# Expert biases of a mixture-of-experts layer: bf16 parts over three rows in place of f32r parts over 128 rows

**Profile.** How to read it: one execution, slowest core, us unless ns; L and a number is a source line. 1 busy time by engine, 2 the same in 40 slices (tenths; PEclk the granted TensorE clock), 3 DMA queues, 4 the chain that set the end, 5 groups by cost and what they waited for, 6 DMA issues and landing times.

```text
span 2514.8 us, 37386 instructions
## 1 busy us (share of the span) xinstructions
PE 2281.8 (91%) x10580; PEld 1678.2 (67%) x10581; DVE 1777.4 (71%) x3338; ACT 1408.2 (56%) x2086; POOL 301.1 (12%) x230
## 2 busy tenths in 40 slices
PE   7999998789898499999999999999999999999990
PEld 3544447567554287877777777877787787887770
DVE  0387785446334667787987889787979979778795
ACT  0268624555221155566766677666757767556672
POOL 0000932100010001110011011010101101011102
PEclk9999998799899599999999999999999999999995
DMA  4100002000203366786997889786979969778774
GB/s 167 67 5 34 1 1 118 0 1 1 93 0 146 112 207 211 230 295 220 356 319 238 282 287 343 259 294 221 362 237 312 356 219 340 263 224 293 225 287 157
DMA packets 79981, 489.28 MB, mean 195 GB/s; under 512 B 12019, under 2 KB 13299, under 8 KB 28691
## 3 DMA queue, kind: packets, MB, share of 16 engines
q1 hardware_dynamic: 66512, 450.06, 50.2%
q0 software_dynamic: 11440, 34.10, 6.1%
q10 hardware_dynamic: 1974, 4.43, 0.5%
HBM read 462.32 MB, written 33.69 MB: 197 GB/s over the span
## 4 chain that ended last, share of the span: by engine, by line
PE 67%; DVE 16%; issue 8%; ACT 3%; DVEq 3%; DMA 2%; ACTq 0%; POOL 0%; POOLq 0%; SPq 0%
DVE wlo L1601 8%; PE ps L795 8%; PE ps L794 8%; PE ps L793 8%; PE ps L535 7%; PE ps L790 6%; PE ps L791 6%; PE ps L546 5%; PE ps L714 4%; PE ps L814 3%; PE ps L696 2%; DVEq L381 2%; PE ps L677 1%; PE ps L684 1%; PE ps L564 1%
## 5 line engine op out<-in xcount | busy, mean ns | idle before, releaser
L1601 DVE TENSOR_TENSOR wlo<-raw,whi 128x1024 fp32r<-128x1024 f32 x776 | 931.3, 1220 | 192.6 <-ACT whi L1085 148.9
L1085 ACT ACTIVATE whi<-raw 128x1024 fp32r<-128x1024 f32 x776 | 818.2, 1060 | 376.5 <-PE ps L795 349.1
L795 PE MATMUL ps<-whi,xlo 128*128 128x512 f32 x1024 | 399.8, 390 | 0.0
L794 PE MATMUL ps<-wlo,xhi 128*128 128x512 f32 x1024 | 399.5, 390 | 0.0
L793 PE MATMUL ps<-whi,xhi 128*128 128x512 f32 x1024 | 399.2, 390 | 0.0
L795 PEld LDWEIGHTS ps<-whi,xlo 128*128 128x128 f32 x1024 | 192.6, 188 | 40.4
L794 PEld LDWEIGHTS ps<-wlo,xhi 128*128 128x128 f32 x1024 | 192.5, 188 | 40.5
L793 PEld LDWEIGHTS ps<-whi,xhi 128*128 128x128 f32 x1024 | 192.8, 188 | 38.2
L793 PE MATMUL ps<-whi,hhi 128*128 128x512 f32 x512 | 210.0, 410 | 0.0
L1815 POOL DMA_INDIRECT acc<-ysb,idx_cur x45 | 70.5, 1567 | 1108.7 <-DVE ysb L1650 626.8
L795 PE MATMUL ps<-whi,hlo 128*128 128x512 f32 x512 | 201.3, 393 | 0.0
(11 more groups left out here) (337 smaller groups left out, 3325.6 us busy)
## 6 DMA issues: line engine op xcount, KB each, us to landing
raw<-in_w_gu SPq DMA_DIRECT2D x260, 1024.0 KB, 5.4
raw<-in_w_dn SPq DMA_DIRECT2D x128, 1024.0 KB
xT<-in_xT SPq DMA_DIRECT2D x2, 2048.0 KB, 15.6
raw<-in_w_out SPq DMA_DIRECT2D x2, 2048.0 KB
h1all<-in_x SPq DMA_DIRECT2D x4, 1024.0 KB, 8.1
hext<-h1all SPq DMA_DIRECT2D x8, 512.0 KB, 11.8
acc<-accst SPq DMA_DIRECT2D x8, 512.0 KB, 2.6
fin<-acc SPq DMA_DIRECT2D x2, 2048.0 KB, 13.2
```

The costliest lines, as they stand in the source:

```text
L794: pe.matmul(bank_ap, hi, wlo[:, slot, col, :], start=False, stop=False)
L795: return pe.matmul(bank_ap, lo, whi[:, slot, col, :], start=False, stop=stop)
L1085: act.activation(whi[:, j % 2, 2 * g:2 * g + 2, :], raw[:, (j + 2) % 3, 2 * g:2 * g + 2, :], ACT.Copy)\
L1601: dve.tensor_tensor(wlo[:, j % 2, s, :], raw[:, (j + 2) % 3, s, :], whi[:, j % 2, s, :].bitcast(f32), ALU.subtract).then_inc(lo_done, 1)
```

**Starting point.**

- time, median of 3 runs: 2516.62 us (2515.53 to 2517.06)
- time of the profiled execution: 2516.62 us
- its span: 2514.8 us
- TensorE products busy: 2281.8 us (91%)
- TensorE weight loads busy: 1678.2 us (67%)
- VectorE busy: 1777.4 us (71%)
- ScalarE busy: 1408.2 us (56%)
- GpSimd busy: 301.1 us (12%)
- chain that ended last, by engine: PE 67%, DVE 16%, issue 8%

**Task.**

```python
def moe(x, w_router, b_router, w_gu, b_gu, w_down, b_down):
    logits = (xf @ w_router + b_router).astype(jnp.float32)
    top_v, top_e = lax.top_k(logits, TOP_EXPERTS)          # 4 of 32
    gates = jax.nn.softmax(top_v, axis=-1)
    ...
    def expert_block(args):
        e, tok, gt = args
        xb = xf[tok]
        gu = xb @ w_gu[e] + b_gu[e]                        # 1024 x 2048
        gate, up = gu[:, :D_EXPERT], gu[:, D_EXPERT:]
        gate = jnp.minimum(gate, SWIGLU_LIMIT)
        up = jnp.clip(up, -SWIGLU_LIMIT, SWIGLU_LIMIT)
        h = (up + 1.0) * gate * jax.nn.sigmoid(SWIGLU_ALPHA * gate)
        y = h @ w_down[e] + b_down[e]                      # 1024 x 1024
        return y * gt[:, None].astype(y.dtype)
```

**Change tried.** The three parts of the bias are rounded to bf16 in place of f32r, so that bpart, bias3 and brow are bf16, and brow has three rows. The bias product takes three rows of a bf16 matrix of ones: of cb, which is on chip already, for block 0, and of a new tail_ones (64 columns of ones, 64 of zeros) for the tail. The three roundings move from ScalarE to GpSimd, and the zeroing of brow and the casts of bias_ones are left out.

```diff
@@ -237,11 +237,11 @@
         ysb = at("ysb", X + 80.5, [P, 2, D])
         slots = at("slots", X + 88.5, [P, NT, 2 * P], bf16)
         slot_iota = at("slot_iota", 57.25, [P, CAP], bf16)
-        bias_ones = at("bias_ones", 58.25, [P, 2, P], f32r)
+        tail_ones = at("tail_ones", 57.75, [P, P], bf16)
         gu = at("gu", X + 92.5, [P, 2, 2, SLAB])
-        brow = at("brow", X + 134.5, [P, 2 * D], f32r)
+        brow = at("brow", X + 134.5, [3, 2 * D], bf16)
         bsrc = at("bsrc", X + 102, [NE, 2 * D])
-        bpart = at("bpart", X + 110, [NE, 3, 2 * D], f32r)
+        bpart = at("bpart", X + 110, [NE, 3, 2 * D], bf16)
         relv = at("relv", 62, [P, NT])
         act_tmp = at("act_tmp", 62.6, [P, 1])
         slot_n = at("slot_n", 62.05, [P, 2, 3])
@@ -259,7 +259,7 @@
 
         ps = [ctx.enter_context(nc.psum_tensor(f"ps{n}", [P, 512], f32)) for n in range(8)]
         hext = nc.dram_tensor("hext", [S, HROW], f32, kind="Internal").ap()
-        bias3 = nc.dram_tensor("bias3", [NE, 3, 2 * D], f32, kind="Internal").ap()
+        bias3 = nc.dram_tensor("bias3", [NE, 3, 2 * D], bf16, kind="Internal").ap()
         acc = nc.dram_tensor("acc", [S, D], f32, kind="Internal").ap()
 
         ident = consts[:, C_ID:C_ID + P]
@@ -359,7 +359,6 @@
         act_table = sem("act_table")
         sum_kept = sem("sum_kept")
         bias_all_in, bias_step, bias_out = sem("bias_all_in"), sem("bias_step"), sem("bias_out")
-        bias_rounded, brow_zero = sem("bias_rounded"), sem("brow_zero")
         tokens_in = sem("tokens_in")
         pool_passed = sem("pool_passed")
         xg_set, all_added = sem("xg_set"), sem("all_added")
@@ -467,8 +466,8 @@
             for t in range(NT):
                 sp.wait_ge(h1_done, t + 1)
                 sp.dma_start(hext[t * P:(t + 1) * P, 0:D], h1all[:, t, :]).then_inc(h_out, 16)
-            sp.wait_ge(bias_rounded, 3)
-            sp.dma_start(bias3, bpart[:, :, :].bitcast(f32)).then_inc(bias_out, 16)
+            sp.wait_ge(bias_step, 6)
+            sp.dma_start(bias3, bpart[:, :, :]).then_inc(bias_out, 16)
             sp.wait_ge(gates_done, 1)
             sp.dma_start(hext[:, D:HROW].rearrange("(t p) e -> p t e", p=P), gates[:, :, :]).then_inc(gate_out, 16)
             for t in range(NT):
@@ -821,7 +820,8 @@
                     bank_n, uses = gu_place(b, j, i, n1, blocks)
                     pe.wait_ge(gu_read[bank_n], since(uses))
                     pe.wait_ge(bgu_in, i * 16 + 16)
-                    pe.matmul(ps[bank_n][:, :], bias_ones[:, b, :], brow[:, j * SLAB:(j + 1) * SLAB], start=True, stop=False)
+                    ones = tail_ones[0:3, :] if b else cb[0:3, 0:P]
+                    pe.matmul(ps[bank_n][:, :], ones, brow[:, j * SLAB:(j + 1) * SLAB], start=True, stop=False)
                     for k in range(KT):
                         if k % 2 == 0 and b == blocks[0]:
                             if j == 0:
@@ -885,7 +885,7 @@
             pe.wait_ge(tokens_in, 1)
             for pair in range(4):
                 turn(xg, (1, 0), pair, (2, 1, 3, 2)[pair], first=pair == 1)
-            pe.wait_ge(tail_const, 6)
+            pe.wait_ge(tail_const, 5)
             with pe.Fori(0, n_items) as i:
                 b1, n1 = entry(1, i, 1), entry(2, i, MAX_ITEMS)
                 with pe.If(b1 > 0):
@@ -1054,9 +1054,6 @@
                     turned(t - 1)
                 if t > 1:
                     router_out(t - 2)
-                if 1 <= t <= 3:
-                    act.wait_ge(bias_step, t)
-                    act.activation(bpart[:, t - 1, :], bsrc[:, :], ACT.Copy).then_inc(bias_rounded, 1)
             turned(NT - 1)
             router_out(NT - 2)
             router_out(NT - 1)
@@ -1073,7 +1070,7 @@
 
             def biases(e):
 
-                act.dma_start(brow[0:3, :].bitcast(f32), bias3[bass.ds(e, 1), :, :].rearrange("o s c -> (o s) c")).then_inc(bgu_in, 16)
+                act.dma_start(brow[:, :], bias3[bass.ds(e, 1), :, :].rearrange("o s c -> (o s) c")).then_inc(bgu_in, 16)
 
             def take_hi(j, pieces, i=0):
 
@@ -1152,12 +1149,9 @@
 
             starts(act, y_done[0:1])
             act.activation(act_tmp[:, :], consts[:, C_COL:C_COL + 1], ACT.Silu).then_inc(act_table, 1)
-            for n in range(2):
-                act.activation(brow[:, n * D:(n + 1) * D], consts[:, 0:D], ACT.Copy, scale=0.0).then_inc(brow_zero, 1)
             act.wait_ge(act_table, 1)
-            act.wait_ge(brow_zero, 2)
             act.wait_ge(bias_out, 16)
-            act.dma_start(brow[0:3, :].bitcast(f32), bias3[0, :, :]).then_inc(bgu_in, 16)
+            act.dma_start(brow[:, :], bias3[0, :, :]).then_inc(bgu_in, 16)
             for b in range(NB):
                 act.wait_ge(out_of[b], len([1 for v in PLACE.values() if v[0] == b]))
             take_hi(0, range(4))
@@ -1698,9 +1692,8 @@
             for t in range(NT):
                 dve.tensor_scalar(slots[:, t, 0:CAP], slot_iota[:, :], relv[:, t:t + 1], None, ALU.is_equal)\
                    .then_inc(slots_done, 1)
-            dve.tensor_copy(bias_ones[:, 0, :], onesf).then_inc(tail_const, 1)
-            dve.tensor_copy(bias_ones[:, 1, 0:TAIL], onesf[:, 0:TAIL]).then_inc(tail_const, 1)
-            dve.tensor_scalar(bias_ones[:, 1, TAIL:P], onesf[:, TAIL:P], 0.0, None, ALU.mult).then_inc(tail_const, 1)
+            dve.memset(tail_ones[:, 0:TAIL], 1.0).then_inc(tail_const, 1)
+            dve.memset(tail_ones[:, TAIL:P], 0.0).then_inc(tail_const, 1)
             dve.memset(hb[TAIL:P, 1, :], 0.0).then_inc(tail_const, 1)
             find_index(1, 2, 0)
             take_lo(0, range(4))
@@ -1791,9 +1784,10 @@
             bs = serial(pool, bias_step)
             up_bias = bsrc[:, :].rearrange("p (j s c) -> p j s c", j=4, s=2)[:, :, 1, :]
             bs(pool.tensor_scalar(up_bias, up_bias, 1.0, None, ALU.add))
-            for k in range(2):
-                pool.wait_ge(bias_rounded, k + 1)
-                bs(pool.tensor_tensor(bsrc[:, :], bsrc[:, :], bpart[:, k, :].bitcast(f32), ALU.subtract))
+            for k in range(3):
+                bs(pool.tensor_copy(bpart[:, k, :], bsrc[:, :]))
+                if k < 2:
+                    bs(pool.tensor_tensor(bsrc[:, :], bsrc[:, :], bpart[:, k, :], ALU.subtract))
 
             for n in range(2):
                 pool.wait_ge(acc_out[n], 8 * NT)
```

**Forecast.** The prediction took TensorE to bound the expert loop; 3.5 us from unhidden loads and up to 1.8 us from bias products made about 4 us, some 3 reaching the end: 2513.5 us, range 2503 to 2526 us.

**After the run.** The kernel now needs 1.2% more time.

The changed kernel is slower: 2547.98 us (median of 4 runs, 2544.07 to 2551.94) against 2516.07 us for the kernel before (4 runs), a ratio of 1.0124 with a 95% interval of 1.0111 to 1.0136, or 31.9 us more. The time forecast was 2513.5 us, with a range up to 2526.

A forecast was written before the change was run, and what follows sets the result against it.

The forecast's parts named there:

- Three rows in place of 128 are not fewer columns, so I expect the 0.23 to stay: Bias products in the expert loop: each still adds 0.23 us to the chain, perhaps 0.01 less, up to 1.8 us in all.
- The rival: Loop's 180 bias products: 0.11 us is a price of changing type or rows, 19.8 us more, 2533 us; slower: 0.22.
- The gain that was forecast: Bias products behind the sixteen small bf16 products: an unhidden f32r weight load goes, 32 items x 0.11 = 3.5 us.
- the roundings on GpSimd would cost nothing: Before the loop: three ScalarE roundings of 1.9 us each are off the path, and GpSimd has long idle stretches there.
- The half microsecond: Path into the loop: two zeroings of brow and three small VectorE casts go, saving under 0.5 us.

**Why the prediction was wrong.**

**The main cause.** The change cut the bias product's contraction from 128 rows to 3. By the traces, the weight loads of the 3-row product and of the 128-row product behind it start later than loads between products of full height, and each of the two steps grows by about the length of its load: both loads stand bare on the path. With only the rows cut and the type left f32r the kernel took 2555.6 us, a ratio of 1.0163 to the kernel before; with only the type changed, at 128 rows, 2516.3 us, a ratio of 1.0003. In the changed kernel the bias product adds 0.32 us in place of 0.23, and the product behind it 0.43 in place of 0.23.

**The step that failed: "Three rows in place of 128 are not fewer columns, so I expect the 0.23 to stay".** The first half holds: a second 3-row product put right behind the first added 0.22 us, about the step of any product of 512 columns. The conclusion doesn't: the bias product's step became 0.32 us, and that of the product behind it 0.43. A step stays at 0.23 only while the load for it is hidden. The rows that the forecast rested on show steps between products that all use the whole array, and it took the step over to a case that they don't cover.

The kernel before had that case elsewhere in its trace: in the stretch ahead of the loop, eight f32 products of 32 rows and 128 columns (L613) stand between products of 128 rows. These are the two edges of one such group (start, duration):

```profile
425.00 0.39 PE L607 MATMUL ps<-w_m,ucT 128*128 128x128 f32 x2
425.32 0.37 PE L613 MATMUL ps<-g_ng,consts 32*128 32x128 f32 x1
```

```profile
426.20 0.27 PE L613 MATMUL ps<-g_ng,consts 32*128 32x128 f32 x1
426.40 0.38 PE L619 MATMUL ps<-mqk 128*128 128x128 f32 x1
```

From the end of one product to the end of the next it is 0.30 us going in and 0.31 coming out, against 0.11 inside the group (seven steps from 425.69 to 426.47): about 0.19 us more at each edge, the length of one f32 load. Both edges of the price could be read there before the change was made.

**The rival was named, but too cheap.** It gave 2533 us, for a switch of type or of rows, at 0.11 us for each of the 180 bias products. The type costs nothing, as the bf16 run at 128 rows shows. The rows were right, and the size was off: one switch there and back costs two bare loads, 0.09 us for the bf16 load (91 ns) and 0.20 for the f32r one (188 ns), so 0.29 us, and 0.18 us net behind the slot products, where 0.11 was paid before. With 148 bias products at 0.29 and the 32 behind the slot products at 0.18 that is 42.9 + 5.8 = 48.7 us. The 0.11 was what one f32r load of 0.19 us adds behind the sixteen small products, at one edge; a detour into another shape has two, each with its whole load.

**How much of it reached the end.** Not all: the loop grew by 29.3 us. TensorE had waited for VectorE 55.3 us in the loop, and waits 29.6 us now, 25.7 less. These are its waits in the changed kernel, and then the same in the kernel before (L813 and L814 are the transposes, L803 and L804 the slot products):

```profile
PE ps L813 <- DVE slot_n L1580: 15.0, 10, 1.8
PE ps L803 <- DVE slots L1574: 5.6, 10, 0.6
PE ps L813 <- DVE hlo L1605: 4.9, 12, 0.4
PE ps L813 <- DVE hb L1617: 4.1, 12, 0.4
```

```profile
PE ps L814 <- DVE slot_n L1586: 21.4, 19, 2.1
PE ps L814 <- DVE hb L1623: 17.7, 18, 1.0
PE ps L804 <- DVE slots L1580: 8.8, 10, 0.9
PE ps L814 <- DVE hlo L1611: 7.4, 18, 0.4
```

48.7 - 25.7 = 23.0 us, which leaves some 6 us of the 29.3. The granted clock can account for them. The loop of the changed kernel's profile has six short stretches at the lower of the clock's two levels, 1.2 GHz, and that of the kernel before has two. One of the six (the 0.50 is the granted clock), and the row just before it, in which TensorE had stood idle for 1.46 us:

```profile
1487.50:1490.00 2.50, 2.50 (x7) 1.93 (x6) 2.50 (x3) 0.04 (x1) 1.82 (x1) 0.50 0.97 328
...
1486.36 0.44 PE L813 MATMUL ps<-consts,hb 128*128 128x128 f32 x2 [1.46 <-DVE slot_n L1580]
```

There products of 512 columns start 0.43 us apart (at 1487.59, 1488.01 and 1488.44 us) in place of 0.23. With some eight products in a stretch that is 1.6 us, and about 6.4 us for the four stretches more, an estimate from these rows. It is one profile of each kernel, and that the change brings such stretches is not shown.

The run with f32r over 3 rows fits: by the same count its price is 148 x 0.40 + 32 x 0.29 = 68.5 us, and the kernel was 40.0 us slower. In both about 0.6 of the price arrived.

**The gain that was forecast.** The forecast was to save 3.5 us, the part of the f32r load that the sixteen slot products don't hide, 32 times 0.11 us. A bf16 bias product at 128 rows does avoid it: the step fell from 0.34 to 0.24 us. The end did not show it: 2516.3 against 2515.6 us, within the interval of about 0.1%. In the changed kernel the step there fell too, from 0.34 to 0.32, and lost far more behind it.

**The rest.** That the roundings on GpSimd would cost nothing was right: moved alone, they gave 2514.6 against 2515.6 us, a ratio of 0.9998. The half microsecond that the zeroing and the casts were to save ahead of the loop can't be seen: the loop began at 885.0 us before and at 886.0 after, and between 880.9 and 887.9 us in the profiles of the experiments.

**Which rows count as the whole.** With the bias product over 3 and over 64 rows the kernel took 2548.0 and 2549.1 us; over 100 rows it took 2515.9, as fast as the kernel before. The Trainium skill's page "TensorEngine Tiling (Array Packing)", section "Available Configurations", lists parts of the array of 32, 64 and 128 rows. The runs agree with it: 3 and 64 rows fit into a part and paid, and 100 rows, which fit only the whole, did not. The Trainium skill's page "TensorE: Matmul & The Clock Gate", section "The mechanism", says in its list of what overlaps that weight loads overlap products in flight only when their row groups differ; just above the list it also lets a load go ahead when it goes to the background weight buffer. By the list's sentence the trace here shows otherwise: loads of 128 rows start under products of the same 128 rows, at 1402.30 us for instance together with the bias product ahead, while the loads that were not hidden are those at a change of rows. The measurement decides.

**What to carry to other kernels.**

In a stream of full-height matmuls keep a small product at full height, the rest of the rows zeros, even if only three rows carry data: it costs the same columns, and its load and the next one stay hidden (100 rows were enough here, 64 were not). If a product over few rows is needed, put such products together, since the price is paid at the switch and not by the product (a second 3-row product behind the first added 0.22 us, one ordinary step). And before a cost per step is taken over from the chain, ask what hides each load in that row, and whether it still does for the new shape; look for the new shape anywhere in the trace, also outside the loop.

**What the runs showed of the hardware.**

- Between a product over 3 or 64 rows and one over 128 the step grows by about the duration of the weight load, on both sides: 0.09 us for a bf16 load of 128 columns (91 ns) and 0.20 us for an f32r one (188 ns). With 100 rows the steps stay at 0.23 and 0.24 us, as with 128.
- The switch is paid once for a group: a second 3-row product behind the first adds 0.22 us.
- A change between f32r and bf16 at full height costs nothing in the time (2516.3 against 2515.6 us): both steps stay at 0.23 us, so that a bf16 product of 512 columns adds as much as an f32r one.
- The duration of the bias product fell (438 to 385 ns on average in the groups of the loop) while what it adds to the chain rose from 0.23 to 0.32 us.
